# The 64 cache-copy transfers move from ScalarE's DMA queue into SyncE's, between the weight pieces

## The chip, the cores and the metric

One core of a Trainium2 chip runs the kernel. The metric is device time in microseconds (us) of one execution; lower is better. The engines are PE (TensorE, matrix products), DVE (VectorE), ACT (ScalarE), POOL (GpSimd) and SP (SyncE, which here only issues transfers). [...] In the profile, q1 is the queue that SP fills, q10 the one that ACT fills, and q0 the one that POOL fills.

## The reference

One inference step of one decoder layer on 256 prompt tokens and 8 sample tokens (264 in all), in float32: an input projection to queries, keys, values and pooling channels; dilated window attention (the 8 samples attend to a cache of 2048 positions); multi-scale pooling; an output projection; cross-attention into 256 memory tokens; and a mixture of 32 experts, two of them for each token. What matters here is that the sample's window caches are also an output: the step returns each cache shifted by one position, with the new key or value at its end.

```python
kcat = jnp.concatenate([cache_k, k_new], axis=1)      # (8, 2049, 12, 64)
vcat = jnp.concatenate([cache_v, v_new], axis=1)
...
return ..., kcat[:, -wb:], vcat[:, -wb:]              # win_k_sample, win_v_sample: rows 1 to 2048
```

So 2047 rows of 3072 bytes have to be copied from input to output for each of 8 samples and for keys and values: 100.6 MB read and as many written, from DRAM to DRAM. They feed nothing else in the kernel; only the kernel's end waits for them.

## The kernel before, in words

**Stages.** The work runs in this order: memory keys and values (weight pieces CK and CV), input projection (seven pieces IN0 to IN6 of w_in, 512 columns each; the last two and a half give the pooling channels), window attention of the prompt interleaved with those channels, the samples' attention, pooling (piece POOLW), output projection (four pieces of w_out, called W0 to W3 here, 512 columns each), cross-attention (piece CQ for its queries, piece CO for its output), the router, and then the 32 experts one after another, each with 4 MB of gate and up weights twice (two halves) and 4 MB of down weights. What stands ahead of the first expert is called the front here.

**Weight pieces.** A piece is 4096 KB and goes into one of two slots of `ring` in turn. `big(i)` (line 408 on) is SP's step for piece i: wait until PE has used piece i-2 (`piece_used`), then issue one DMA (line 428) that fills the slot. SP does this in program order, with small stores and loads in between, each behind its own wait. A DMA of one queue is worked off behind those that were issued into that queue before it.

**Copy parts.** `cache_part` cuts each of the 16 caches into four parts (three of 512 rows, one of 496 and a rest of 15 rows in a DMA of its own), 64 parts in all. Each part is one DMA from DRAM to DRAM, 16 strands of 32 rows. Before the change it is a function of ACT's program (line 1223 on) and is called from many places there, behind a copy or an activation: two at the first memory keys, one at every fourth transposition of x, one or two at each input column block, one at each of the 16 tiles of the output projection (`tile_square`, then `cache_part`, then the KT8 copy), eight in the cross-attention, five in CO's output tiles. Its DMAs are issued on lines 1235 and 1237. They signal `copied`, which only SP's last lines wait for.

**The samples' keys.** After the input projection's first columns DVE normalises the sample's queries and keys (`head_norm`, `qk_normed`); SP stores them to DRAM (lines 458 and 459, semaphore `sample_stored`); POOL, which waits for that store, then loads for each of 8 samples the strided key rows and the broadcast query (`key_rows`: lines 560 to 563 and 570). DVE multiplies and reduces them (`sample_scores`, lines 1639 and 1640). DVE's order is fixed: sample 0, sample 1, sample 2, and then five rounds of one softmax pair (`enter`, line 1665 on), one more sample and one `normalise`. PE's `turn_probs` waits for `normalise`.

**The query weights.** When CQ has landed, DVE scales it in place in four steps (line 1781, `wq_scaled`) while PE works on the last tiles of the output projection; PE's first product of the cross-attention (line 917) waits for all four.

Of the kernel before, what the change touches and what calls it, by code (L numbers as in the profile page):

```python
# [20 lines left out]
NB = 8  # L21
# [9 lines left out]
WB = 2048  # L31
# [117 lines left out]
def hybrid_decoder_layer(nc, a):  # L149
    with ExitStack() as ctx:  # L150
# [226 lines left out]
        def a_at(name, j=0):  # L377
            return nth(A_ORDER, name, j)
# [31 lines left out]
        def _(sp):  # L410
# [18 lines left out]

            for t in range(2):  # L430
                sp.dma_start(memr[:, t], a["mem_prompt"][0, P * t:P * t + P]).then_inc(mem_landed[t], 16)
# [7 lines left out]
            for w, lo, n in (("w_rg", 0, NG), ("w_re", NG, NE)):  # L439
                sp.dma_start(wr[:, :, lo:lo + n], a[w][0].rearrange("(k p) n -> p k n", p=P)).then_inc(router_landed, 16)  # L440
            sp.dma_start(b36[:, NG:36], a["b_re"].to_broadcast([P, NE])).then_inc(router_landed, 16)

            big(IN0)
# [6 lines left out]
                .then_inc(bias_landed, 16)  # L450
            big(IN0 + 1)
            sp.wait_ge(mk_normed, 3)
            sp.dma_start(a["mem_k_prompt"][0, 0].rearrange("(t p) h e -> p t (h e)", p=P), mk).then_inc(mem_stored, 16)
            sp.dma_start(a["mem_v_prompt"][0, 0].rearrange("(t p) h e -> p t (h e)", p=P), mv).then_inc(mem_stored, 16)
            for i in range(IN0 + 2, IN0 + 5):
                big(i)
            sp.wait_ge(qk_normed, 1)
# [6 lines left out]
            big(IN0 + 5)  # L464
            sp.wait_ge(a_freed, a_at("sin", 4))
# [15 lines left out]
            for i in range(WOUT + 1, CO + 1):  # L481
                big(i)

# [30 lines left out]
            sp.dma_start(down1[0], w1[:, 0:2]).then_inc(dn1_landed, 16)  # L514
            piece_used(sp, CO)
# [694 lines left out]
        def _(act):  # L1210
# [13 lines left out]
            parts = 0  # L1224

            def cache_part(n=1):

                nonlocal parts
                for _ in range(n):
                    b, kv, q = parts // 8, parts // 4 % 2, parts % 4  # L1230
                    parts += 1
                    src = a[("cache_win_k", "cache_win_v")[kv]][0, b, 1:WB].rearrange("s h e -> s (h e)")
                    dst = a[("win_k_sample", "win_v_sample")[kv]][0, b, 0:WB - 1].rearrange("s h e -> s (h e)")
                    if q == 3:
                        act.dma_start(dst[2032:WB - 1], src[2032:WB - 1]).then_inc(copied, 16)
                    r = slice(512 * q, 512 * q + 512 if q < 3 else 2032)
                    act.dma_start(dst[r].rearrange("(j e) n -> e j n", e=16), src[r].rearrange("(j e) n -> e j n", e=16))\
                        .then_inc(copied, 16)
# [36 lines left out]
            cache_part(2)  # L1275
            for k in range(KT):
                freed(copy(xT[:, k, :], filled("x")[:, 0:TOK]))
                if k % 4 == 3:
                    cache_part()
# [7 lines left out]
            cache_part(2)  # L1287
            for pair in range(2):
                freed(copy(mkT[:, 2 * pair:2 * pair + 2, :].rearrange("p j t -> p (j t)"), filled("mk")[:, :]))
            cache_part(2)  # L1290

            for n in range(5):
                width = 512 if n < 4 else 256
                if n == 3:
                    act.wait_ge(a_freed, na)
                    act.wait_ge(v_freed, v_at("in", 2))
                    for done, t in enumerate((2, 0, 1)):
                        if done:
                            act.wait_ge(qk_normed, done)
                        head_squares(z, t, P if t < 2 else NB, 2 * AW, sq, 2 * H)  # L1300
                freed(copy(z[:, 0, 512 * n:512 * n + width], filled("in")[:, 0:width]))
                cache_part((2, 2, 2, 1, 0)[n])
# [4 lines left out]
                cache_part((2, 2, 2, 1, 1)[n])  # L1307

            def channels(j):
                freed(copy(uT[:, j, PAD:UW], filled("u")[:, 0:TOK]))  # L1310
                if j not in (0, 6):
                    cache_part()
# [72 lines left out]
            for j in range(UT):  # L1385
                freed(nc.scalar.mul(mixP[:, j, :], filled("map")[:, 0:TOK], gT[:, 4 * KT + j:4 * KT + j + 1]))
                if j in (6, 9):
                    cache_part()
# [9 lines left out]
            for o in range(KT):  # L1398
                tile_square(o, v_freed, v_at("out", o), 0)
                cache_part()  # L1400
                freed(copy(KT8[:, o // 2, :, P * (o % 2):P * (o % 2) + P], filled("kT")[:, :].rearrange("p (h m) -> p h m", h=XH)))
# [25 lines left out]
            cache_part()  # L1427
            query_square(1)
            cache_part()
            query_root(0)  # L1430
            cache_part()
            query_square(2)
            cache_part()
# [3 lines left out]
            cache_part()  # L1437
# [3 lines left out]
            cache_part()  # L1441
# [5 lines left out]
            cache_part()  # L1447
# [13 lines left out]
            cache_part()  # L1461
# [16 lines left out]
            for o in range(KT):  # L1478
                tile_square(o, co_added, o + 1, KT - 1)
                if o in (0, 3, 6, 9, 12):  # L1480
                    cache_part()
                if o >= 6 and o % 4 == 2:
                    rows_back((o - 6) // 4)
# [4 lines left out]
            assert parts == 8 * NB, parts  # L1488
# [604 lines left out]
```

## Time and profile before

| | |
|---|---|
| median of 3 runs | 1555.86 us (1551.88 to 1565.65) |
| the profiled execution's own time | 1556.78 us |
| its span in the profile | 1555.0 us |
| mean granted TensorE clock | 0.93 |
| PE busy, share of the span | 80% |
| DMA traffic | 608.85 MB, mean 392 GB/s |
| PE's first product of the first expert starts at | 624.71 us |

The span is the time between the first and the last instruction that the profile shows; the execution's own time is 1.8 us longer. A transfer's row gives the issue; its landing is told as the time from the issue until its semaphore is complete.

### The profile page before, as it was taken

What the parts mean: (1) busy time and instruction counts of PE and PEld (TensorE: products, weight loads), DVE (VectorE), ACT (ScalarE), POOL (GpSimd) and SP (SyncE); (2) the same over time, 40 slices, a digit from 0 to 9 for tenths busy, and PEclk for the clock granted to TensorE, in tenths of its full rate; (3) what the DMA queues carried; (4) which work ended last, traced back from release to release, by engine and by line L of the source; (5) the groups of instructions that cost most, each with busy time, mean ns of one, the idle gap of its engine ahead of it and who ended that gap; (6) DMA issues with size and microseconds to landing.
All of it is one profiled execution on the core that took longest, in us unless ns stands there. A gap on an engine that the chain in (4) does not pass through costs nothing.

```text
span 1555.0 us, 23502 instructions
## 1 busy us (share of the span) xinstructions
PE 1249.6 (80%) x10063; PEld 648.6 (42%) x10063; DVE 501.3 (32%) x1042; ACT 194.1 (12%) x465; POOL 59.6 (4%) x111
## 2 busy tenths in 40 slices
PE   7989999999999997786776766776776776677677
PEld 4444468766878764332222222222322222222222
DVE  2300165740103314333323323323332432332333
ACT  3200012311111323010000000000000000000000
POOL 2000022221100000000000000000000000000000
PEclk9999999998999998899998898899898998999898
DMA  9999999979998998799999999999999999999997
GB/s 355 367 367 363 307 329 391 363 256 389 380 398 327 368 403 314 323 400 426 428 426 425 427 427 424 427 427 425 427 427 425 426 429 425 425 428 428 423 428 311
DMA packets 114030, 608.85 MB, mean 392 GB/s; under 512 B 11198, under 2 KB 14421, under 8 KB 79785
## 3 DMA queue, kind: packets, MB, share of 16 engines
q1 hardware_dynamic: 72027, 479.04, 74.8%
q10 hardware_dynamic: 34550, 100.80, 17.9%
q0 software_dynamic: 7408, 28.37, 5.2%
q8 instruction: 34, 0.56, 0.1%
q14 instruction: 11, 0.09, 0.0%
HBM read 603.16 MB, written 106.18 MB: 456 GB/s over the span
## 4 chain that ended last, share of the span: by engine, by line
DMA 51%; PE 42%; DVE 2%; issue 1%; ACTq 1%; SPq 1%; ACT 1%; POOL 0%; DVEq 0%
DMA ring<-in_w_e_up_dram 46%; PE pb L1135 10%; PE pb L654 10%; PE pb L740 4%; PE pb L899 4%; DMA ring<-in_w_out_dram 2%; PE pb L917 2%; PE pb L682 2%; DMA ring<-in_w_cq_dram 2%; PE pb L1026 1%; PE pb L660 1%; SPq L489 1%; DMA ring<-Z 1%; PE pb L858 1%; PE pb L868 1%
## 5 line engine op out<-in xcount | busy, mean ns | idle before, releaser
L1135 PE MATMUL pb<-ring,xT 128*32 128x256 f32 x4096 | 311.5, 471 | 196.6 <-DMA ring<-in_w_e_up_dram 191.2
L1135 PEld LDWEIGHTS pb<-ring,xT 128*32 128x32 f32 x4096 | 154.1, 134 | 377.1 <-DMA ring<-in_w_e_up_dram 240.7
L2012 DVE TENSOR_TENSOR Z<-pb,Z 128x512 f32<-128x512 f32 x248 | 153.6, 681 | 339.7 <-PE pb L1090 339.7
L654 PE MATMUL pb<-ring,hreg 128*128 128x512 f32 (+1 forms) x320 | 128.5, 562 | 4.0 <-issue 4.0
L1165 PE MATMUL pb<-ring,xT 128*32 128x512 f32 x960 | 109.2, 595 | 0.0
L1090 PE MATMUL pb<-xT 32*128 32x512 f32 x744 | 102.9, 623 | 0.0
L1066 PE MATMUL pb<-Z,xT 128*32 128x512 f32 (+1 forms) x768 | 95.1, 609 | 3.0 <-DVE xT L1990 3.0
L654 PEld LDWEIGHTS pb<-ring,hreg 128*128 128x128 f32 x320 | 61.4, 193 | 68.0 <-issue 66.3
L899 PE MATMUL pb<-hreg,ring 128*128 128x264 f32 x320 | 78.7, 404 | 2.8 <-DMA ring<-in_w_out_dram 2.8
L740 PE MATMUL pb<-hreg,ring 128*128 128x264 f32 x320 | 75.3, 395 | 0.2 <-DMA ring<-in_w_in_dram 0.2
L1506 ACT ACTIVATE xT<-pb 128x128 f32<-128x128 f32 x32 | 8.9, 277 | 523.9 <-PE pb L1135 523.9
L899 PEld LDWEIGHTS pb<-hreg,ring 128*128 128x128 f32 x320 | 62.7, 200 | 14.1 <-DMA ring<-in_w_out_dram 3.3
L740 PEld LDWEIGHTS pb<-hreg,ring 128*128 128x128 f32 x320 | 61.2, 193 | 12.6 <-ACT Z L1333 1.3
L2036 DVE TENSOR_SCALAR xT<-xT 128x128 f32<-128x128 f32 x32 | 7.3, 227 | 155.1 <-ACT xT L1506 155.1
L2009 DVE TENSOR_TENSOR Z<-pb,Z 128x512 f32<-128x512 f32 x31 | 21.4, 691 | 99.1 <-PE pb L1090 99.1
L1165 PEld LDWEIGHTS pb<-ring,xT 128*32 128x32 f32 x960 | 28.1, 109 | 54.5 <-issue 53.9
L899 PE MATMUL pb<-Z,ring 128*128 128x264 f32 x192 | 45.3, 386 | 0.0
L1143 PE MATMUL pb<-ident,xT 128*128 128x128 f32 x32 | 10.5, 328 | 40.0 <-DVE xT L2042 40.0
L1066 PEld LDWEIGHTS pb<-Z,xT 128*32 128x32 f32 (+1 forms) x768 | 18.6, 108 | 54.4 <-issue 50.7
L1074 PE MATMUL pb<-ident,xT 128*128 128x128 f32 x128 | 20.2, 280 | 25.3 <-ACT xT L1497 25.3
L1770 DVE TENSOR_TENSOR xT<-pb,xT 128x264 f32<-128x264 f32 x16 | 6.9, 431 | 103.4 <-PE pb L899 103.4
L899 PEld LDWEIGHTS pb<-Z,ring 128*128 128x128 f32 x192 | 36.5, 190 | 6.2
(331 smaller groups left out, 1121.9 us busy)
## 6 DMA issues: line engine op xcount, KB each, us to landing
ring<-in_w_e_gate_dram SPq DMA_DIRECT2D x63, 2048.0 KB, 19.0
ring<-in_w_e_up_dram SPq DMA_DIRECT2D x63, 2048.0 KB, 23.5
ring<-in_w_e_down_dram SPq DMA_DIRECT2D x30, 4096.0 KB, 22.1
out_win_k_sample_dram<-in_cache_win_k_dram ACTq DMA_DIRECT2D x24, 1536.0 KB, 14.8
out_win_v_sample_dram<-in_cache_win_v_dram ACTq DMA_DIRECT2D x24, 1536.0 KB, 14.3
ring<-in_w_in_dram SPq DMA_DIRECT2D x7, 4096.0 KB, 29.7
ring<-in_w_out_dram SPq DMA_DIRECT2D x4, 4096.0 KB, 33.2
out_win_k_sample_dram<-in_cache_win_k_dram ACTq DMA_DIRECT2D x8, 1488.0 KB, 15.5
```

Of the source, the lines that this page charges most:

```text
L654: last = mm(bk[:, 0:n], xt[:, k, tile * P:tile * P + P], w[:, k, 0:n], start=(k == 0), stop=(k == KT - 1))
L682: last = mm(bk[:, :], hmT[:, k, tile * P:tile * P + P], wk(CK)[:, k, :], start=(k == 0), stop=(k == KT - 1))
L740: last = mm(bk[:, 0:TOK], w[:, k, :], hT[:, k, :], start=(k == 0), stop=(k == KT - 1))
L899: last = mm(bk[:, 0:TOK], w[:, k, :], mix(k), start=(i == 0), stop=(i == KT - 1))
L917: last = mm(bk[:, 0:TOK], wk(CQ)[:, k, XD * h:XD * h + XD], xT[:, k, :], start=(k == 0), stop=(k == KT - 1))
L1066: last = mm(pb[0][32 * c:32 * c + 32, :], pick[0:n, t, :], xn[0:n, t, 512 * c:512 * c + 512], start=(t == 0), stop=(t == 2))
L1074: last = nc.tensor.transpose(pb[0][:, P * j:P * j + P], xe[:, P * j:P * j + P], ident[:])
L1090: last = mm(out, GT[r, cols], yo[r, :], start=True, stop=True)
L1135: last = mm(pb[1][32 * c:32 * c + 32, 0:256], XT[:, k % 4, 32 * (k // 4):32 * (k // 4) + 32], w[:, :, k8, P * c:P * c + P], start=(k == 0) ...
L1165: last = mm(pb[3][32 * c:32 * c + 32, :], aT[:, 32 * f:32 * f + 32], w[f][:, 512 * c:512 * c + 512], start=(f == 0), stop=(f == 3))
L2009: last = V.tensor_tensor(x3s, banks[0][:, :], x3s, ALU.add)
L2012: last = V.tensor_tensor(d, banks[c][:, :], d, ALU.add)
```

## The change

`cache_part` moves unchanged from ACT's program into SP's, so that its DMAs are issued by SP. ACT's calls go. SP calls it at 15 points: two parts ahead of IN0, five ahead of IN1, five, five, five and three behind IN1 to IN4, four each behind IN5 and IN6, three ahead of W0, five each behind W1 to W3, four each behind CQ and CO, and the last five behind the first expert's first weights. Order of the parts, their size and shape, and the semaphore stay.

```diff
@@ SP @@
+            def cache_part(n=1):
+                ...
+                    if q == 3:
+                        sp.dma_start(dst[2032:WB - 1], src[2032:WB - 1]).then_inc(copied, 16)
+                    r = slice(512 * q, 512 * q + 512 if q < 3 else 2032)
+                    sp.dma_start(dst[r].rearrange("(j e) n -> e j n", e=16), src[r].rearrange("(j e) n -> e j n", e=16))\
+                        .then_inc(copied, 16)
...
+            cache_part(2)
             big(IN0)
...
+            cache_part(5)
             big(IN0 + 1)
...
+            cache_part(5)
             for i in range(IN0 + 2, IN0 + 5):
                 big(i)
+                cache_part((5, 5, 3)[i - IN0 - 2])
             sp.wait_ge(qk_normed, 1)
             sp.dma_start(qs_dram[:, :], z[0:NB, 2, 0:AW]).then_inc(sample_stored, 16)
...
             big(IN0 + 5)
+            cache_part(4)
...
             big(IN0 + 6)
+            cache_part(4)
...
+            cache_part(3)
             big(WOUT)
...
             for i in range(WOUT + 1, CO + 1):
                 big(i)
+                cache_part(5 if i < CQ else 4)
...
             sp.dma_start(down1[0], w1[:, 0:2]).then_inc(dn1_landed, 16)
+            cache_part(5)
             piece_used(sp, CO)
             gate_up(0, 0, 1)
@@ ACT, one of many places @@
             for o in range(KT):
                 tile_square(o, co_added, o + 1, KT - 1)
-                if o in (0, 3, 6, 9, 12):
-                    cache_part()
```

SP's order about the store of the samples' queries, before: three pieces (IN2 to IN4) stand ahead of the store (`sample_queries`), and IN5 behind it. A name left of the arrow is written, one right of it read; `in_w_in_dram` is w_in.

```order
L428 DMA ring<-in_w_in_dram 128x16x512 x3
L458 DMA sample_queries<-Z 8x768
L459 DMA out_win_k_sample_dram<-Z 8x768
L462 DMA out_win_k_prompt_dram<-Z 128x2x768
L428 DMA ring<-in_w_in_dram 128x16x512
```

The same place in the changed kernel, from IN4 to IN5 (`16x32x768` is a copy part, `16x31x768` a short one, `16x720` its rest):

```order
L428 DMA ring<-in_w_in_dram 128x16x512
L443 DMA out_win_v_sample_dram<-in_cache_win_v_dram 16x32x768
L441 DMA out_win_v_sample_dram<-in_cache_win_v_dram 16x720
L443 DMA out_win_v_sample_dram<-in_cache_win_v_dram 16x31x768
L443 DMA out_win_k_sample_dram<-in_cache_win_k_dram 16x32x768
L478 DMA sample_queries<-Z 8x768
L479 DMA out_win_k_sample_dram<-Z 8x768
L482 DMA out_win_k_prompt_dram<-Z 128x2x768
L428 DMA ring<-in_w_in_dram 128x16x512
```

Three parts now stand between IN4 and the store, and 22 more ahead of IN4.

SP's order from the last pieces of the output projection to the first expert weights, before:

```order
L428 DMA ring<-in_w_out_dram 128x16x512 x3
L428 DMA ring<-in_w_cq_dram 128x16x512
L428 DMA ring<-in_w_co_dram 128x4x2048
L489 DMA ring<-in_w_e_gate_dram 128x4096
L489 DMA ring<-in_w_e_up_dram 128x4096
```

The same place in the changed kernel, from W3 to CO:

```order
L428 DMA ring<-in_w_out_dram 128x16x512
L443 DMA out_win_v_sample_dram<-in_cache_win_v_dram 16x32x768
L441 DMA out_win_v_sample_dram<-in_cache_win_v_dram 16x720
L443 DMA out_win_v_sample_dram<-in_cache_win_v_dram 16x31x768
L443 DMA out_win_k_sample_dram<-in_cache_win_k_dram 16x32x768 x3
L428 DMA ring<-in_w_cq_dram 128x16x512
L441 DMA out_win_k_sample_dram<-in_cache_win_k_dram 16x720
L443 DMA out_win_k_sample_dram<-in_cache_win_k_dram 16x31x768
L443 DMA out_win_v_sample_dram<-in_cache_win_v_dram 16x32x768 x3
L428 DMA ring<-in_w_co_dram 128x4x2048
```

Five parts stand between W3 and CQ (as many behind W1 and W2), and four between CQ and CO.

ACT's order where CO's first output tiles are squared, before (`L1243` with `Z<-xT` or `psm<-xT` squares a tile, `L1462` and `L1464` hand on the samples' values):

```order
L1424 COPY hreg<-pb 128x256
L1237 DMA out_win_k_sample_dram<-in_cache_win_k_dram 16x32x768
L1462 COPY Z<-pb 128x128
L1424 COPY hreg<-pb 128x256
L1464 COPY hreg<-pb 128x4x8
L1243 ACTIVATE Z<-xT 128x264
L1235 DMA out_win_k_sample_dram<-in_cache_win_k_dram 16x720
L1237 DMA out_win_k_sample_dram<-in_cache_win_k_dram 16x31x768
L1243 ACTIVATE psm<-xT 128x264 x3
```

The same place in the changed kernel:

```order
L1423 COPY hreg<-pb 128x256
L1453 COPY Z<-pb 128x128
L1423 COPY hreg<-pb 128x256
L1455 COPY hreg<-pb 128x4x8
L1254 ACTIVATE Z<-xT 128x264
L1254 ACTIVATE psm<-xT 128x264 x6
```

The issues are gone from between ACT's computations; nothing else in ACT's order has moved.

## Rows read from the trace of the kernel before

**Rows 1.** The page's fourth part: the chain that ended last, by engine.

```profile
DMA 51%; PE 42%; DVE 2%; issue 1%; ACTq 1%; SPq 1%; ACT 1%; POOL 0%; DVEq 0%
```

**Rows 2.** Windows: stretch, length; busy us per engine; last PE clock, DMA share, GB/s.

```profile
41.00:197.00 156.00, 152.03 (x744) 74.08 (x743) 29.16 (x50) 15.79 (x41) 0.00 (x0) 0.98 1.00 351
...
640.00:1500.00 860.00, 611.63 (x6374) 234.66 (x6372) 284.79 (x587) 61.62 (x147) 0.00 (x0) 0.90 1.01 425
...
80.00:100.00 20.00, 16.03 (x37) 7.16 (x36) 3.42 (x3) 1.07 (x2) 0.00 (x0) 0.83 1.01 334
```

**Rows 3.** Chain in order of time (start us, us, what): the first expert's first products.

```profile
624.71 8.81 PE pb L1135 x128
```

**Rows 4.** DMA issues: count, KB each, median us to landing.

```profile
out_win_k_sample_dram<-in_cache_win_k_dram ACTq DMA_DIRECT2D x24, 1536.0 KB, 14.8
```

**Rows 5.** Queues from 60 to 70 us: packets, MB, share of 16 engines.

```profile
q10 hardware_dynamic: 804, 2.40, 60.8%
q1 hardware_dynamic: 804, 1.63, 42.2%
```

**Rows 6.** Queues: total of 160 to 165; q10 of 180-190, 520-530, 580-590 us.

```profile
DMA packets 987, 2.03 MB, mean 407 GB/s; under 512 B 5, under 2 KB 5, under 8 KB 987
...
q10 hardware_dynamic: 1039, 3.10, 101.3%
...
q10 hardware_dynamic: 1111, 3.31, 101.3%
...
q10 hardware_dynamic: 1075, 3.20, 100.5%
```

**Rows 7.** Chain in order of time, first pieces: IN0 from 86.06, later columns 174.39.

```profile
82.09 3.97 issue
86.06 17.02 PE pb L654 x32
...
174.39 27.66 PE pb L654 x64
```

**Rows 8.** DMA issues from 48 to 49 us: IN0, KB, us to landing.

```profile
ring<-in_w_in_dram SPq DMA_DIRECT2D x1, 4096.0 KB, 37.6
```

**Rows 9.** Timelines of POOL and DVE: start, us, line, xcount [idle before, releaser].

```profile
204.87 0.54 POOL L560 DMA_DIRECT2D ring<-in_cache_win_k_dram  x1 [194.01 <-DMA out_win_k_sample_dram<-Z]
...
206.92 0.57 POOL L570 DMA_DIRECT2D Z<-sample_queries  x1
...
220.24 2.55 DVE L1639 TENSOR_TENSOR ring<-ring,Z 128x2304 f32<-128x2304 f32 x1
...
240.15 2.56 DVE L1639 TENSOR_TENSOR ring<-ring,Z 128x2304 f32<-128x2304 f32 x1 [4.18 <-DMA Z<-sample_queries]
...
253.40 0.29 DVE L1665 CUSTOM_DVE_ANT_0 Z<-pb,ring 128x128 f32<-128x128 f32 x1 [8.11 <-PE pb L769]
```

**Rows 10.** The tile sample_queries: time of its transfers to landing.

```profile
DMA to landing us min/median/max: 6.1/9.5/14.8
```

**Rows 11.** PE's waits up to 640 us: total, times, longest.

```profile
PE pb L899 <- DMA ring<-in_w_out_dram: 2.8, 2, 2.5
...
PE pb L868 <- DMA ring<-Z: 2.2, 1, 2.2
```

**Rows 12.** SP's timeline at W1 (first row), then the chain at CQ.

```profile
363.33 69.93 SPq L428 DMA_DIRECT2D ring<-in_w_out_dram  x3
...
463.65 25.74 DMA ring<-in_w_cq_dram
...
499.05 14.51 PE pb L917 x64
```

**Rows 13.** Timelines of ACT and PE about 560 us.

```profile
556.41 9.60 ACTq L1235 DMA_DIRECT2D out_win_k_sample_dram<-in_cache_win_k_dram  x1
...
553.23 0.33 PE L997 MATMUL pb<-ident,Z 128*128 128x128 f32 x1 [0.95 <-ACT Z L1462]
...
569.05 0.64 PE L1006 MATMUL pb<-xT,wr 128*36 128x264 f32 x2 [1.96 <-DVE xT L1851]
```

More of the change, by code:

```diff
@@ L428, in big @@
                 sp.dma_start(dst, src).then_inc(w_landed[i % 2], 16)
+            parts = 0
+            def cache_part(n=1):
+                nonlocal parts
+                for _ in range(n):
+                    b, kv, q = parts // 8, parts // 4 % 2, parts % 4
+                    parts += 1
+                    src = a[("cache_win_k", "cache_win_v")[kv]][0, b, 1:WB].rearrange("s h e -> s (h e)")
+                    dst = a[("win_k_sample", "win_v_sample")[kv]][0, b, 0:WB - 1].rearrange("s h e -> s (h e)")
+                    if q == 3:
[3 more added lines that the diff above has]
+                        .then_inc(copied, 16)
             for t in range(2):
@@ L514, in _ @@
             sp.dma_start(down1[0], w1[:, 0:2]).then_inc(dn1_landed, 16)
+            cache_part(5)
+            assert parts == 8 * NB, parts
             piece_used(sp, CO)
@@ L1222, in freed @@
                 ins.then_inc(a_freed, 1)
[L1224 to L1238, printed above, removed]
             def square(out, src, **kw):
@@ L1274, in _ @@
             freed(nc.scalar.mul(mk[:, 0, :], filled("ck")[:, :], st[:, 21:22]))
-            cache_part(2)
             for k in range(KT):
                 freed(copy(xT[:, k, :], filled("x")[:, 0:TOK]))
-                if k % 4 == 3:
-                    cache_part()
             act.wait_ge(a_freed, a_at("ck"))
@@ L1286, in _ @@
             freed(nc.scalar.mul(mv[:, 0, :], filled("cv")[:, :], st[:, 21:22]))
-            cache_part(2)
             for pair in range(2):
                 freed(copy(mkT[:, 2 * pair:2 * pair + 2, :].rearrange("p j t -> p (j t)"), filled("mk")[:, :]))
-            cache_part(2)
             for n in range(5):
@@ L1301, in _ @@
                 freed(copy(z[:, 0, 512 * n:512 * n + width], filled("in")[:, 0:width]))
-                cache_part((2, 2, 2, 1, 0)[n])
                 bk, w = filled("sin"), width // 4
@@ L1306, in _ @@
                 freed(last)
-                cache_part((2, 2, 2, 1, 1)[n])
             def channels(j):
                 freed(copy(uT[:, j, PAD:UW], filled("u")[:, 0:TOK]))
-                if j not in (0, 6):
-                    cache_part()
             def channel_rows(first, end):
@@ L1386, in _ @@
                 freed(nc.scalar.mul(mixP[:, j, :], filled("map")[:, 0:TOK], gT[:, 4 * KT + j:4 * KT + j + 1]))
-                if j in (6, 9):
-                    cache_part()
             freed(copy(z[:, :, 0:2 * TOK].rearrange("p g (i t) -> p g i t", i=2)[:, :, :, SEQ:TOK],
@@ L1399, in _ @@
                 tile_square(o, v_freed, v_at("out", o), 0)
-                cache_part()
                 freed(copy(KT8[:, o // 2, :, P * (o % 2):P * (o % 2) + P], filled("kT")[:, :].rearrange("p (h m) -> p h m", h=XH)))
@@ L1426, in _ @@
             query_square(0)
-            cache_part()
             query_square(1)
-            cache_part()
             query_root(0)
-            cache_part()
             query_square(2)
-            cache_part()
             query_root(1)
@@ L1436, in _ @@
             cross_exps(0)
-            cache_part()
             cross_turned(0)
@@ L1440, in _ @@
             nc.scalar.activation(st[:, 26:27], st[:, 25:26], ACT.Sqrt)
-            cache_part()
             query_square(3)
@@ L1446, in _ @@
             cross_turned(1)
-            cache_part()
             cross_exps(3)
@@ L1460, in _ @@
             cross_value(2)
-            cache_part()
             freed(copy(osb, filled("xsvals")[:, 0:XD]))
@@ L1479, in _ @@
                 tile_square(o, co_added, o + 1, KT - 1)
-                if o in (0, 3, 6, 9, 12):
-                    cache_part()
                 if o >= 6 and o % 4 == 2:
@@ L1487, in _ @@
             rows_back(3)
-            assert parts == 8 * NB, parts
             act.wait_ge(exp_in, 1)
```

## Prediction

> **What bounds the kernel now.** I read the chain's shares first: it is about half DMA and half PE [rows 1], which are two stages, not a mixture. The windows part them [rows 2]. From 640 to 1500 us the DMA share is 1.01 at 425 GB/s while PE is busy for 612 of 860 us: the experts are bound by their weights, which the change does not touch. In the front, for which the stretch from 41 to 197 us stands here, PE is busy for 152 of 156 us: the front is bound by PE. But the DMA share there is 1.00 as well, at only 351 GB/s. So the DMA engines have next to no time left in the front, and anything that makes them less efficient turns up as late data. The expert stage begins with PE's product at 624.71 us [rows 3], and everything behind it runs at the weights' pace; so the change in time is the shift of that one moment. I work out this shift on the profiled execution (1556.78 us, 0.9 us above the median of the runs, which is within their spread).
>
> **What a part costs in either queue.** A part is 1536 KB, 1.573 MB [rows 4]. Where ACT's queue ran alone, it moved 3.10, 3.31 and 3.20 MB in 10 us, a mean of 3.20 at a share of 1.0 [rows 6]; so a part alone takes 4.9 us. A weight piece is 4096 KB, 4.194 MB [rows 8]; at the 407 GB/s of a stretch that was nearly all weights [rows 6] it takes 10.3 us. From 60 to 70 us both ran side by side, with 804 packets each: 2.40 MB of copies and 1.63 MB of weights [rows 5]. Alone these would have taken 2.40/1.573 x 4.9 = 7.5 and 1.63/4.194 x 10.3 = 4.0 us, together 11.5; they took 10. Two queues side by side thus save 1.5 us in each 1.53 parts, 1.0 us a part. In one queue a part is worked off behind its piece and not beside it, so this saving goes, except beside POOL's transfers. No row shows parts in SP's queue; the bounds are 3.9 us a part (nothing lost) and 5.1 (the slowest of the three stretches), and I take 4.9, to which the lone queue is nearest.
>
> **IN0 earlier: -7.2 us, until the next step.** Before, IN0 took 37.6 us to land [rows 8], and PE stood 3.97 us for it; the products behind the gap took 17.02 us, where the later ones take 27.66/2 = 13.83 [rows 7]. In the 20 us about the gap the granted clock averaged 0.83 [rows 2], between its two levels of 1.2 and 2.4 GHz: PE had stood and then went on slowly, which cost 3.2 us more. IN0 was issued at 48 us [rows 8], behind small loads that shared the engines with ACT's first parts; as these now come later, I estimate 43 us for the changed kernel. There IN0 lands behind two parts by 43 + 2 x 4.9 + 10.3 + 2 = 65, so both costs go.
>
> **The samples' queries later: +9.3 us in all.** SP's store of the queries now stands behind 25 parts and five pieces in one queue. From about 43 us: 25 x 4.9 = 122.5, 5 x 10.3 = 51.5, and 6.4 for the bias rows and two stores (2.6 MB at 407 GB/s): 223, with 2 us for the landing 225 to 226. A piece and its five parts are 34.8 us of transfers, more than PE's 27.66 us of products for a piece [rows 7] and the samples' few us beside them, so the queue does not run dry. (The pieces themselves stay ahead of PE: IN4, the last, lands three parts ahead of the store, at 211, and PE wants it when DVE takes IN3's last columns, just ahead of 220.24 [rows 9].) Before, the store had released POOL at 204.87 [rows 9]: 21 us earlier. Behind POOL stands the whole chain of samples. The first query load is issued 2.05 us after POOL's start [rows 9] and takes a median of 9.5 us [rows 10]; so the first product on DVE, at 220.24 before [rows 9], comes at 226 + 2 + 9.5 = 237.5. Two samples at 5.1 us each (two operations of 2.55) end at 247.7; the third, asked for when the first is done (242.6), comes at 242.6 + 0.5 + 2 + 9.5 = 254.6 and ends at 259.7. Then the softmax begins, at 253.40 before, where DVE had stood 8.11 us for PE [rows 9]. So the third sample's end, before at 240.15 + 5.1 = 245.3 [rows 9], shifts by 14.4; DVE's 8.11 take up most of it, and 6.3 are left. PE waits for this softmax, so whatever it gained at IN0 it stands here: the 7.2 us are gone, the shift is +6.3, and a stand of 13 us will be followed by slow products as at IN0, +3: +9.3.
>
> **Values and output projection: -4.8.** Between IN6 and W1 only seven parts stand, and none behind W0, so POOL's value rows compete with less; PE's wait for them, 2.2 us, and the 2.8 us for late pieces of w_out [rows 11] can go, since each piece is now worked off ahead of its parts. W1 is issued at 363.33 [rows 12] + 9.3 - 2.2, say 370.5.
>
> **CQ later: +8.5.** In line are W1, W2, W3 and CQ with 15 parts: 4 x 10.3 + 15 x 4.9 = 114.7. POOL's 15 loads of cached memory (128 x 2 x 512 floats each), 7.9 MB, take 19.3 us more and save 7.9/1.63 x 1.5 = 7.2 beside the parts: 126.8. CQ lands at 370.5 + 126.8 + 2 = 499.3, before at 463.65 + 25.74 = 489.39 [rows 12]. From there DVE needs 9.66 us of scaling until PE's first product at 499.05 [rows 12], so that comes at 509.0, +10. PE is through with the output projection only 9.3 - 4.8 = 4.5 us later than before, and stands: 5.5 us more for the wait and 3 for the slow products after it make the total shift 13.
>
> **ACT no longer stands: -2.9.** ACT's issue at 556.41 blocked it for 9.60 us; of the stands of ACT about this place PE felt 0.95 and 1.96 us [rows 13]. The other issues lie under PE. SP takes over 80 DMA issues (64 parts and 16 rests). What it has queued behind a blocked issue is the next piece, which waits for PE anyway, or one of the small stores counted above. The last five parts stand ahead of the second half of the first expert's weights: from CQ's landing at 499 there follow 13 parts (64 us) and 14.7 MB of weights (36 us at 407 GB/s), which reach 599. That half is issued after CO's last product, some 20 us ahead of 624.71 [rows 3] and 10 later than before, at about 614: nothing is lost there.
>
> **Sum:** +13 - 2.9 = +10, so 1556.8 + 10 = 1567 us.
>
> **Rivals.**
> *The front becomes bound by DMA outright (slower).* If a part costs 5.1 us and POOL's loads save nothing beside the parts, the store's 25 parts add 5 us, and the softmax shift is 11 + 3; W1 is issued at 375 and CQ lands at 375 + 41.2 + 76.5 + 19.3 + 2 = 514, PE's first cross product at 524 instead of 499. With the slow products and without ACT's stands this is +25: 1582.  For it: the DMA share of 1.00 before [rows 2]. Against it: 4.9 is the mean of three stretches, and POOL's packets do run beside others.
>
> *The queues' overlap costs nothing to give up (faster).* The rule is that only the order matters: a part costs 3.9 us in line too. Then the store lands near 43 + 98 + 51.5 + 6.4 + 2 = 201, no later than before; the 7.2 us of IN0, the 2.2 and 2.8 us and ACT's 2.9 are all gained, and CQ lands 15 us earlier than I have it, before DVE asks: -15, 1542. It decides if three parts and a piece take under 23 us in line. Against it: the three lone stretches [rows 6] beside the shared one [rows 5].
> The Trainium skill (DMA: Bandwidth & Descriptors, section "Rules for kernel authors") says that spreading DMAs over SP, ACT and GpSimd does not help bandwidth, as all run on the same 16 engines and interleave; it only saves issue time. By that rule this rival would be the likeliest. The trace does not agree: 403 GB/s side by side, 320 for the copies alone.
>
> *It makes no difference.* The store is late but DVE's slack takes all of it, and CQ lands as before because the order puts it ahead: the small gains of 2.9, 2.2 and 2.8 stay, less a few us: 1553.
>
> **How the numbers follow.** The forecast has a chance of 0.42, DMA-bound 0.25, overlap for nothing 0.18, no difference 0.15. The likeliest's own range is 1555 to 1580: the part's cost moves the store by 5 us and CQ by 3 or more either way. The range of 8 in 10 goes from 1545 to 1588 and leaves out the ends of the first two rivals. A measurement here tells about 1% (15.6 us) from no change. Slower by more than that: 0.25 and 0.12 of the forecast's 0.42, 0.37. Faster by more: the far end of one rival, 0.10. The rest, 0.53, lies within 1%.
>
> **What would show it.** Right: the stretches with parts alone in q1 run near 320 GB/s; IN0 lands before 70 us and PE's gap of 3.97 us is gone; POOL's first key rows start at 220 to 235 instead of 205, and PE stands about 10 us ahead of the first transposed probabilities; PE stands ahead of its first cross product, released by DVE's scaling after a CQ that landed near 500; no ACT issue blocks at 556. Wrong: q1 moves parts at 380 GB/s or more; POOL starts at 210 or before; or PE waits for weight pieces of w_in or for the first expert's second half, which I expect not to be late.

## The result, and the profile after

The changed kernel took 1577.11 us (median of 5 runs, 1572.96 to 1579.92) against 1555.86 (5 runs, 1551.88 to 1566.98). By these medians it is 21 us slower, where 11 had been forecast. The ratio on record is 1.0104, with an interval of [1.0064, 1.0145]; that is 16 us, between 10 and 23. The time lies in the forecast's range; whether the loss is above 1% the interval leaves open. The account below follows two profiled executions, of 1556.78 us before and 1578.18 after, and so a loss of 21 us; the runs of the kernel before alone lie 15 us apart.

The chain that ended last, by engine, on the page of the kernel after:

```profile
DMA 52%; PE 36%; SPq 7%; DVE 3%; issue 1%; ACT 1%; POOL 0%; DVEq 0%; POOLq 0%; ACTq 0%
```

Beside [rows 1], PE has fallen from 42 to 36% and SP's issuing has risen from 1 to 7%. The first expert's first products, which answer to [rows 3] (chain: start us, us, what), come 21.8 us later:

```profile
646.50 8.61 PE pb L1161 x128
```

The whole loss of this pair therefore lies ahead of this moment. The front up to it, in the kernel before (columns as in [rows 2]):

```profile
0.00:624.71 624.71, 586.12 (x3179) 394.05 (x3179) 188.79 (x394) 127.15 (x305) 59.59 (x111) 0.97 0.96 353
```

and in the kernel after:

```profile
0.00:646.50 646.50, 589.84 (x3179) 397.40 (x3179) 188.96 (x394) 125.85 (x305) 59.59 (x111) 0.95 0.96 341
```

353 GB/s over 624.71 us and 341 over 646.50 are both about 220.5 MB. The DMA share is how busy the core's 16 DMA engines were, which work off all queues. It reads 0.96 in both windows, but that is too coarse here. The transfers by queue in the same two windows (packets, MB, share of the 16 engines), first before:

```profile
q10 hardware_dynamic: 34486, 100.73, 44.5%
q1 hardware_dynamic: 36907, 91.05, 38.8%
q0 software_dynamic: 7408, 28.37, 12.9%
```

and after:

```profile
q1 hardware_dynamic: 70955, 191.67, 82.6%
q0 software_dynamic: 7408, 28.37, 12.7%
```

With 0.3 and 0.4% for small queues that is 96.5 and 95.7%, or 603 and 619 us of busy engines. So some 16 of the 21.8 us are the same bytes moved more slowly. Divided by the share, which gives the rate at a full share, it was 366 GB/s before and 356 after. The other 6 us are engines that stood idle longer. The waits below are the places at which PE felt both.

PE's waits in the front of the kernel after (who waits <- for what: us in all, times, longest):

```profile
PE pb L943 <- DVE ring L1769: 11.3, 1, 11.3
...
PE pb L925 <- DMA ring<-in_w_out_dram: 7.2, 1, 7.2
PE pb L804 <- DVEq L1668: 5.4, 1, 5.4
...
PE pb L766 <- DMA ring<-in_w_in_dram: 4.0, 1, 4.0
PE pb L866 <- DMA ring<-in_state_pool_dram: 3.2, 1, 3.2
```

How far PE's work is behind that of the kernel before, read from the same instruction in both timelines:

| place on PE | forecast | measured |
|---|---|---|
| IN0's products done | -7.2 | -3.7 |
| first probabilities and the slow products behind them | +9.3 | +9.7 |
| products of the pooling state | +9.3 | +14.8 |
| first tile of the output projection done | +7.1 | +7.9 |
| output projection done | +4.5 | +12.1 |
| first cross product | +10.0 | +23.1 |
| CO's stage begins | +13 | +25.3 |
| CO's last output product begins | +10 | +20.6 |
| first expert | +10 | +21.8 |

The samples' path, POOL's first key rows and DVE's first product (timelines, as [rows 9]):

```profile
226.69 0.54 POOL L586 DMA_DIRECT2D ring<-in_cache_win_k_dram  x1 [215.82 <-DMA out_win_k_sample_dram<-Z]
...
238.12 2.56 DVE L1627 TENSOR_TENSOR ring<-ring,Z 128x2304 f32<-128x2304 f32 x1 [21.49 <-DMA Z<-sample_queries]
```

Both are where the forecast had put them (226 and 237.5). Then the pooling state and CQ (chain):

```profile
301.64 7.03 SPq L428
308.71 25.29 DMA ring<-in_state_pool_dram
334.04 3.35 PE pb L866 x24
...
450.36 18.14 SPq L443
...
483.03 29.44 DMA ring<-in_w_cq_dram
...
522.13 16.69 PE pb L943 x64
```

CQ landed at 483.03 + 29.44 = 512.5, 23 us later than in [rows 12], and PE's cross product stands as far behind. SP itself stood 18.14 us in a single issue of a part; the one of [rows 13] on ACT took 9.60. An issue of SP at 410.50, ahead of which it had waited for PE, took 0.41 us. That the long ones wait for room in a full queue is inferred from this and was not tried.

### The profile page after: what moved, and what is told of

Same layout as the page of the kernel before. It is cut to its first block, busy times and chain, and to the rows that moved or that the text cites. A ratio compares the mean times of both kernels' runs of the same rounds, so it can differ in the third digit from the quotient of the medians.

```text
span 1576.4 us, 23502 instructions
## 1 busy us (share of the span) xinstructions
PE 1253.3 (80%) x10063; PEld 652.1 (41%) x10063; DVE 501.4 (32%) x1042; ACT 192.9 (12%) x465; POOL 59.6 (4%) x111
## 4 chain that ended last, share of the span: by engine, by line
DMA 52%; PE 36%; SPq 7%; DVE 3%; issue 1%; ACT 1%; POOL 0%; DVEq 0%; POOLq 0%; ACTq 0%
DMA ring<-in_w_e_up_dram 45%; PE pb L1161 10%; PE pb L680 5%; SPq L443 5%; PE pb L925 4%; PE pb L766 2%; PE pb L943 2%; DMA ring<-in_w_cq_dram 2%; PE pb L1052 2%; PE pb L708 2%; DMA ring<-in_state_pool_dram 2%; DMA Z<-sample_queries 1%; SPq L428 1%; DMA out_win_k_sample_dram<-Z 1%; SPq L513 1%
## 5 line engine op out<-in xcount | busy, mean ns | idle before, releaser
L943 PE MATMUL pb<-xT,ring 128*128 128x264 f32 x128 | 31.5, 408 | 12.8 <-DVE ring L1769 11.3
L1100 PE MATMUL pb<-ident,xT 128*128 128x128 f32 x128 | 20.6, 285 | 25.3 <-ACT xT L1485 25.3
```

The costliest lines, as they stand in the source:

```text
L943: last = mm(bk[:, 0:TOK], wk(CQ)[:, k, XD * h:XD * h + XD], xT[:, k, :], start=(k == 0), stop=(k == KT - 1))
```

## Experiments

All ratios are to the kernel before, run beside each of them on the same chip; its own median there was 1562 to 1565 us, so ratios and not times are to be compared with the 1.0104 of the change. Each trace is of one execution. How far two executions can differ, the run with the last five parts by SP shows: its order is that of the kernel before up to CO's output tiles, and yet PE came there 9.3 us later. Single waits and moments below are therefore good to some us at best.

| run | median us | ratio, 95% interval |
|---|---|---|
| store by POOL | 1578.12 | 1.0097 [1.0058, 1.0135] |
| pooling state by POOL | 1574.21 | 1.0092 [1.0058, 1.0125] |
| CQ ahead of five parts | 1564.62 | 1.0025 [1.0000, 1.0049] |
| all three | 1555.44 | 0.9950 [0.9918, 0.9982] |
| and four fewer ahead of IN4 | 1552.34 | 0.9930 [0.9897, 0.9963] |
| and 16 parts by ACT | 1553.78 | 0.9933 [0.9907, 0.9959] |
| before, last five parts by SP | 1559.06 | 0.9977 [0.9946, 1.0008] |
| before, and two fewer ahead of IN0 | 1556.56 | 0.9952 [0.9926, 0.9978] |

**What the second queue is worth, by itself.** Two kernels of transfers alone.

```diff
             for i in range(12):
                 piece(sp, i)
-                cache_part(sp, 4)
...
+        @block.scalar
+        def _(act):
+            cache_part(act, 48)
```

> A kernel of transfers alone: 12 weight pieces of 4096 KB (w_in, w_out, CQ) into five slots in turn and 48 copy parts of 1536 KB, all issued by SP, four parts behind each piece; everything else of the computation is left out. To be set beside the same transfers in two queues. Theory (side by side saves, in line this goes): 48 x 5.0 + 12 x 10.3 = 364 us from the first to the last transfer, at about 345 GB/s. Rival (only the order matters): as long as in two queues, within 2%.

> The same 12 pieces and 48 parts, the parts issued by ACT into its own queue and the pieces by SP; everything else is left out. Theory: with 1.0 us saved for each part that runs beside a piece, 364 - 48 = 316 us; if the pieces are through long before the parts, somewhat more, up to 330. Rival: as long as in one queue, 364, within 2%.

One queue (page: span, and packets, bytes, mean rate):

```profile
span 365.4 us, 91 instructions
...
DMA packets 50112, 125.83 MB, mean 344 GB/s; under 512 B 960, under 2 KB 960, under 8 KB 50112
```

Two queues:

```profile
span 318.9 us, 91 instructions
...
DMA packets 50112, 125.83 MB, mean 395 GB/s; under 512 B 960, under 2 KB 960, under 8 KB 50112
```

Each ran once. 46.5 us for 48 parts: 0.97 us a part, the 1.0 read from [rows 5, 6]. Whole pieces with four parts behind each cost more in one queue than in two. In the front of the kernel the price was far lower: 16 us of busy engines for 64 parts, a quarter of a us a part. Why it was lower was not tried; before, ACT's queue stood alone in some stretches [rows 6], and after, POOL's loads still ran beside the parts. The Trainium skill ("DMA: Bandwidth & Descriptors", section "Issuing engines are not separate DMA queues") says that issuing from several engines only saves a sequencer's issue time; here it gave 15% more bytes in the same time, with the same packets, and the measurement decides.

**Is it the second queue, or the mixture?** The same transfers in one queue, but each piece in quarters with a part behind each; and the parts alone, in two queues. These too ran once each, on another chip than the first two.

```diff
-            sp.dma_start(slot..., src).then_inc(landed[i % 5], 16)
+            for q in range(4):
+                sp.dma_start(dst[:, 4 * q:4 * q + 4], src[:, 4 * q:4 * q + 4]).then_inc(landed[i % 5], 16)
+                cache_part(sp, 1)
```

```diff
-                piece(sp, i)
-                cache_part(sp, 4)
+            cache_part(sp, 24)
...
+            cache_part(act, 24)
```

> The 12 pieces and 48 parts all in SP's queue as in the run with one queue, but each piece is cut into four loads of 1024 KB with one part behind each; everything else is left out. Theory (in one queue a part is worked off behind its piece, however fine the order): 360 to 367 us, as with whole pieces (365.4). Rival (the order was only too coarse): towards the 318.9 us of two queues, 320 to 335.

> The 48 copy parts alone, 24 issued by SP and 24 by ACT into their own queues, without any weight piece; everything else is left out. Theory (a part saves time only beside a transfer of another kind): 48 x 4.9 to 5.1 = 235 to 245 us, 310 to 320 GB/s, as in one queue. Rival (any second queue helps): 48 x 3.9 = 187 us, near 400 GB/s.

The finer line:

```profile
span 328.3 us, 127 instructions
...
DMA packets 50689, 125.84 MB, mean 383 GB/s; under 512 B 1536, under 2 KB 1536, under 8 KB 50688
```

The parts alone, in two queues:

```profile
span 253.3 us, 76 instructions
...
GB/s 208 306 343 311 320 351 298 351 325 348 312 339 337 328 319 331 329 310 342 331 303 336 339 318 320 332 317 309 308 338 312 331 345 294 348 333 183 52 43 23
```

My theory fell on the first and held on the second, though the 253.3 us lie above its 235 to 245: the last four of the 40 slices of the span, 25 us, moved little. Until then a second queue gave copies alone some 325 GB/s, hardly more than the 320 of ACT's lone queue [rows 6]. And one queue is nearly enough, if loads and copies alternate every 1 to 1.5 MB: 328.3 us, 37 of the 46.5 us back. At their rates apart (75.5 MB at 325 GB/s, 50.3 MB at 407 [rows 6]) the two kinds would have taken 356 us (an estimate). So what saves time is copies moving beside loads; whole pieces with four parts behind each keep them apart. The Trainium skill ("DMA: Bandwidth & Descriptors", section "Two DMAs through the same engine are not ordered") says that the descriptors of one queue start in order but are pipelined, with reading and writing in separate queues. This run's 383 GB/s in one queue fits that, but does not show it by itself.

**The store of the samples' queries.**

```diff
@@ SP @@
-            sp.wait_ge(qk_normed, 1)
-            sp.dma_start(qs_dram[:, :], z[0:NB, 2, 0:AW]).then_inc(sample_stored, 16)
...
@@ POOL, ahead of the wait for sample_stored @@
+            pool.wait_ge(qk_normed, 1)
+            pool.dma_start(qs_dram[:, :], z[0:NB, 2, 0:AW]).then_inc(sample_stored, 16)
...
```

> The changed kernel, but the two stores of the samples' queries and keys are issued by POOL into its own queue, as soon as they are normalised, and not by SP behind 25 parts. Theory (the late store is one of several transfers that stand late in SP's full queue): the store is issued near 194 us, POOL's key rows start at 200 to 207 instead of 226.69, and PE's wait of 5.39 us ahead of the probabilities goes; but the pooling state, which stands behind parts in the same queue, still lands near 332, so PE waits about 10 us there instead of 3.21, and the time falls by only 1 to 3 us: 1574 to 1576 against the 1577 of the changed kernel. Rival (the store is what costs): PE comes to the pooling state 8 us earlier, the state too, and the time falls by 8: 1569.

POOL's timeline, and below it two of PE's waits:

```profile
194.22 0.53 POOL L618 DMA_DIRECT2D sample_queries<-Z  x1 [183.37 <-DVE Z L1566]
...
200.84 0.56 POOL L582 DMA_DIRECT2D ring<-in_cache_win_k_dram  x1 [5.58 <-DMA out_win_k_sample_dram<-Z]
```

```profile
PE pb L680 <- DMA ring<-in_w_in_dram: 8.5, 1, 8.5
...
PE pb L766 <- DMA ring<-in_w_in_dram: 6.1, 1, 6.1
```

The samples start 26 us earlier, and PE's wait for the probabilities falls from 5.4 to 0.6 us. The two ratios, 1.0097 and 1.0104, with intervals of some 6 us to either side, can't tell a gain of 1 us from one of 8. The trace can: PE now stands for IN4 and IN6 instead, 14.6 us, and the first expert starts where it did (646.50):

```profile
646.55 8.84 PE pb L1161 x128
```

I had named the wrong place for the next wait (the pooling state), but the reason holds: remove one late transfer from a full queue and the next one is waited for.

**The pooling state.**

```diff
@@ SP @@
-            sp.dma_start(state[0:NB * HIST, :], ...).then_inc(state_landed, 16)
@@ POOL, behind the key rows @@
+            piece_used(pool, IN0 + 5)
+            pool.dma_start(state[0:NB * HIST, :], ...).then_inc(state_landed, 16)
```

> The changed kernel, but the load of the pooling state is issued by POOL into its own queue, ahead of the samples' value rows, and not by SP behind the parts after IN6. Theory: the state lands by 315 instead of 334, PE's wait of 3.21 us and the slow products after it go, W1 is issued 4 to 5 us earlier and CQ lands 4 to 5 us earlier; the time falls by 4 to 5: 1572 to 1573. Rival (SP's queue is the bound anyway): the wait goes, but PE waits as long for W0 or CQ, and the time stays at 1577.

PE's wait for the state is gone, and CQ lands at 477.56 + 29.53 = 507.1 instead of 512.5:

```profile
477.56 29.53 DMA ring<-in_w_cq_dram
```

The profile says 5 us (the first expert starts at 640.98), the ratios 2 (1.0104 to 1.0092) with intervals wider than either: the size is not settled.

**CQ ahead of five parts.**

```diff
-                cache_part(5 if i < CQ else 4)
+                cache_part((5, 5, 0, 4, 4)[i - WOUT - 1])
...
-            cache_part(5)
+            cache_part(10)
```

> The changed kernel, but the five parts between W3 and CQ stand behind the first expert's first weights with the last five (ten there). Theory: CQ is issued when its slot is free, near 472 instead of 483, with five parts (24 us) less ahead of it, and lands near 490 instead of 512.5; PE's wait of 11.28 us and the slow products after it go, the ten parts end near 620, before the first expert's second half is wanted: the time falls by 12 to 14, to 1563 to 1565. Rival (the DMA engines have no time left, so the parts are paid later): the first expert's weights come late by as much, and the time stays within 3 us of 1577.

The ratio falls from 1.0104 to 1.0025, some 12 us, as expected. PE's wait of 11.3 us for the scaled CQ is no longer there, and the first expert starts at 631.41 instead of 646.50:

```profile
631.41 8.85 PE pb L1161 x128
```

The ten parts at the end cost nothing that shows. The kernel after had left the engines idle there: from 597 to 623 us their share was 0.48.

**All three, and then four parts fewer ahead of IN4.** The first kernel has the edits of the store and of the pooling state, and the counts on the minus side here (the last line stands behind the first expert's first weights); the second has those on the plus side, and also 4 instead of 5 parts ahead of and behind IN1 and 4 instead of 3 ahead of W0:

```diff
-                cache_part((5, 5, 3)[i - IN0 - 2])
+                cache_part((4, 4, 3)[i - IN0 - 2])
...
-                cache_part((4, 4, 1, 5, 6)[i - WOUT - 1])
+                cache_part((4, 4, 2, 6, 6)[i - WOUT - 1])
...
-            cache_part(8)
+            cache_part(9)
```

> Store and pooling state by POOL, and the parts behind W1, W2, W3, CQ and CO and the first expert's first weights are 4, 4, 1, 5, 6 and 8 instead of 5, 5, 5, 4, 4 and 5. Theory (the changed kernel's loss is three waits for transfers that stand behind parts): the losses of 8, 5 and 14 us all go, the gain at IN0 of 3.7 is left, and the time is 1549 to 1555, at or just below the kernel before. Rival (in line the queue moves too little for the front, whatever the order): a wait for a weight piece takes the place of each, and the time is 1565 or more.

> As the run with store and pooling state by POOL and 4, 4, 1, 5, 6 and 8 parts, but with four parts fewer ahead of IN4 (2, 4, 4, 4, 4), where PE waited 20.3 us for IN4; they stand ahead of W0, of CQ (one more), of CO (one more) and behind the first expert's first weights. Theory (the DMA engines are the bound of the whole front, with little time left): PE's wait at IN4 goes, but the parts are paid later; only what the DMA engines still stood idle is gained, 0 to 8 us: 1547 to 1555, and the front moves 353 GB/s as before. Rival (the wait for IN4 is itself the loss): 20 us and the slow products after it are gained: 1533 to 1538.

All three together beat the kernel before by half a percent (0.9950). The front of that run (window up to the first expert):

```profile
0.00:623.50 623.50, 576.15 (x3180) 388.55 (x3180) 188.69 (x394) 125.65 (x305) 61.23 (x114) 0.97 1.00 353
```

Its longest wait of PE behind the start:

```profile
PE pb L681 <- DMA ring<-in_w_in_dram: 20.3, 1, 20.3
```

So part of the rival came true as well: a long wait for a weight piece took the place of the three, but the time did not follow it. The share has gone from 0.96 to 1.00. 353 GB/s at a share of 1.00 is no better than the changed kernel's 341 at 0.957 (356 for a full share; the kernel before has 366): what was lost by the line is still lost, and the idle engines' time pays for it. All profiles divide this way: 364 to 366 GB/s for a full share in the three with 57 parts or more in ACT's queue, 353 to 357 in the seven with 48 or more in SP's. And though PE stood 20.3 us for IN4, taking four parts away from there gained 2 thousandths (0.995 to 0.993), which is within the intervals, and not 20 us. The trace of the second kernel shows where the rest went (window up to the first expert, then PE's first expert products):

```profile
0.00:614.70 614.70, 583.78 (x3179) 392.05 (x3179) 189.07 (x394) 125.74 (x305) 61.23 (x114) 0.97 1.00 353
```

```profile
614.72 5.23 PE L1162 MATMUL pb<-ring,xT 128*32 128x256 f32 x64 [0.60 <-DVEq L1950]
624.95 5.23 PE L1162 MATMUL pb<-ring,xT 128*32 128x256 f32 x64 [5.00 <-DMA ring<-in_w_e_up_dram]
```

The wait for IN4 is gone and the first expert starts 8.8 us earlier, at the same 353 GB/s. But then PE stands 5.0 us for the first expert's second half, ahead of which nine parts lie in the queue (eight in the first kernel), and the second expert's first products, at 640.79, come only 2 us earlier than in the first kernel (642.76). The parts were paid later, as the theory had it. This second kernel, at 0.993, is the fastest of this study, together with the next.

**The copies beside W1 to CQ again.** That kernel, with the 16 parts from W1 to behind CQ issued by ACT, one at each output tile:

```diff
@@ ACT @@
                 tile_square(o, v_freed, v_at("out", o), 0)
+                cache_part()
@@ SP @@
-                cache_part((4, 4, 2, 6, 6)[i - WOUT - 1])
+                if i == CO:
+                    parts += 16
+                    cache_part(6)
```

> As the run with four parts fewer ahead of IN4, but the 16 parts from W1 to behind CQ are issued by ACT, one at each output tile as in the kernel before, and so run beside W0 to CQ in a second queue; 33 parts stand in SP's queue ahead of W0 and 15 behind CO and the first expert's first weights. Theory (two queues save up to 1.0 us a part): from W1's issue to CQ's landing the DMA engines move 390 GB/s or more instead of some 375, and the time falls by 5 to 10 us below the 1552 of that run: 1542 to 1547. Rival (in the kernel the saving is too small to count, POOL's loads being beside the parts anyway): 1552 within 3 us.

Windows of that run, from W1's issue to CQ's landing, and two stretches of it:

```profile
360.50:488.60 128.10, 121.97 (x577) 103.25 (x569) 12.14 (x30) 14.31 (x29) 10.85 (x15) 0.99 0.98 371
...
397.00:470.00 73.00, 70.63 (x337) 60.12 (x336) 7.73 (x20) 10.08 (x20) 6.48 (x9) 1.00 1.01 389
...
470.00:488.60 18.60, 18.60 (x90) 15.90 (x89) 0.77 (x2) 1.01 (x2) 0.00 (x0) 1.00 0.88 345
```

A miss: no time was gained (0.9933 against 0.9930). The middle runs at 389 GB/s, near the 390 expected, but the stretch as a whole at 371, as the engines' share falls to 0.88 at its end. The edit did two things, however: six of the 16 parts had stood behind CQ in line and now ran beside it. CQ landed at 488.6, where the run before it has 476.2, and PE stood for it, which it had not done there:

```profile
PE pb L946 <- DVE ring L1789: 7.1, 1, 7.1
```

The first expert starts at 621.48 instead of 614.72, though without the 5.0 us of wait for its second half. So this run doesn't tell whether the second queue saved anything; parts beside W0 to W3 alone were not tried.

**Parts of the change alone, on the kernel before.**

```diff
@@ ACT, CO's squares @@
-                if o in (0, 3, 6, 9, 12):
-                    cache_part()
@@ SP @@
             sp.dma_start(down1[0], w1[:, 0:2]).then_inc(dn1_landed, 16)
+            cache_part(5)
```

> The kernel before, with only the last five parts (those at CO's squares, where ACT stood 9.60 us) issued by SP behind the first expert's first weights. Theory (PE felt 2.9 us of ACT's stands): PE's waits of 0.95 us for ACT and 1.96 us for the normalised columns go, the first expert's first product comes 2 to 3 us earlier than at 624.71, and the ratio to the kernel before is 0.998. Rival (the five parts in SP's queue hold up the first expert's weights, or the stands had slack): the first product comes at 624 to 626 and the ratio is 1.000 or more.

From the product that starts CO's stage to the last one of it (chain), in the kernel before:

```profile
540.45 3.62 PE pb L975 x64
...
597.83 1.99 PE pb L1026 x8
```

and with the five parts in SP's queue:

```profile
549.75 3.62 PE pb L992 x64
...
602.43 1.99 PE pb L1043 x8
```

57.4 and 52.7 us: 4.7 less, where 2.9 was expected; the kernel after has the same 52.7 (565.72 to 618.39). The first expert, expected at about 622, starts at 630.53 in this execution, which was 9.3 us behind already at CO's start (PE had stood 3.4, 3.1 and 5.6 us for pieces of w_in, against 4.0 and 0.2 in the kernel before); less these 9.3 it would be 621.2. The ratio, 0.9977, is what was expected, but its interval reaches 1. The second run moves two parts more, from ahead of IN0:

```diff
@@ ACT, first memory keys @@
-            cache_part(2)
@@ SP, behind down1[0] @@
-            cache_part(5)
+            cache_part(7)
```

> The kernel before, with two of the ten parts that ACT issues ahead of IN0's landing (those at the first memory keys) and the last five issued by SP behind the first expert's first weights; the other 57 stay in ACT's queue. Theory (the queues side by side keep their saving; of IN0's late landing two parts, some 7 us, go): IN0 lands by 80, PE's wait of 3.97 us and its slow products go, the first expert's first product comes near 616 instead of 624.71, the front moves more than 353 GB/s, and the ratio to the kernel before is 0.994. Rival (the DMA engines are full; the seven parts at the end are paid there): the first product stays at 623 or later and the ratio is 0.998 to 1.002.

Its ratio is 0.9952, near the 0.994 expected, but not by the way expected. The front (to 620 us) moved 350 GB/s, not more; the profiled execution, the slowest of its ten, has the first expert at 628.11, so that its trace doesn't show where the gain lies; and PE's wait went from IN0 to IN1:

```profile
PE pb L671 <- DMA ring<-in_w_in_dram: 4.2, 1, 4.2
```

## Why the prediction was right, and where it was short

**The cause was right.** A part in line costs about what it costs alone. Between the landings of IN2, IN3 and IN4 (144.2, 180.7, 215.8 us) the queue worked off five parts and a piece twice, in 36.5 and 35.1 us (windows of the kernel after):

```profile
144.20:180.70 36.50, 36.50 (x206) 17.82 (x205) 4.83 (x7) 1.62 (x5) 0.00 (x0) 1.00 1.03 365
180.70:215.80 35.10, 35.10 (x202) 16.89 (x200) 18.08 (x19) 6.62 (x11) 0.00 (x0) 1.00 1.01 351
```

Less 10.3 for the piece that is a mean of 25.5/5 = 5.1 us a part, the upper bound of the step on the part's cost; 4.9 was taken. The kernel of transfers in one queue gives (365.4 - 12 x 10.3)/48 = 5.0. But the queue had moved more in those 71.6 us (columns as in the result's rows by queue):

```profile
q1 hardware_dynamic: 9943, 25.58, 102.0%
```

Ten parts and two pieces are 24.1 MB. So when the last bytes of a piece land, transfers behind it are under way already, and by the rate of this stretch (358 GB/s) a part took 4.7. What I said to go with the cost, that one queue works a part off behind its piece and not beside it, is thus not strict even for whole pieces, and the finer line shows that it does not hold for small ones.

**IN0 earlier: half right.** IN0 landed at 43.3 + 20.9 = 64.2 (65 forecast), and the wait and the slow products went. 3.7 us were gained and not 7.2, because PE's granted clock fell in the stretch ahead of it instead (two windows of 5 us; the one from 53 to 58 has 0.50, the lower level):

```profile
50.00:55.00 5.00, 5.00 (x19) 2.70 (x18) 1.14 (x3) 1.99 (x5) 0.00 (x0) 0.71 1.00 327
55.00:60.00 5.00, 5.00 (x9) 2.34 (x9) 4.68 (x12) 0.00 (x0) 0.00 (x0) 0.60 1.06 402
```

**The samples' queries: right in time, wrong in part of its mechanism.** 226.69 and 238.12 us came out as worked out, and so did the shift, +9.7 for +9.3. But "the pieces themselves stay ahead of PE" failed, and with it one of the signs of being wrong came true: PE stood 4.0 us for a piece of w_in (IN5). The shift did not grow by it, because the samples' chain on DVE set when the probabilities came; PE, later by this and by the smaller gain at IN0, only waited less for them (5.4 us instead of 13). The probabilities themselves came 6.9 us later (6.3 forecast), the rest is slow products (3 forecast). The store alone, taken out of the line, showed the next piece just behind it.

**Values and output projection: the step that failed.** From +9.3 the shift was to fall to +4.5 at the end of the output projection, because fewer parts compete there. It rose by 5.0 at the pooling state, which stands behind IN6's four parts and POOLW and which I had not worked out. It then did fall, by 6.9 to the first tile, but less by the waits than by the clock: before, PE had stood for the value rows and went on slowly (10.04 us for the first tile, 0.66 granted from 365 to 380), and after, that tile took 7.21. And W3, which I had counted ahead of its need, came late (7.2 us of wait). At the end it stood at +12.1. Mostly because of the state W1 was issued at 377.4 instead of 370.5.

**CQ: mis-sized.** From W1's issue to CQ's landing 128.8 us were forecast, 135.1 measured. The rate was the forecast's: its 48.2 MB in 128.8 us are 374 GB/s, and 375 were measured. But SP's queue moved more in this time than the 40.4 MB of four pieces and 15 parts that I had counted in it:

```profile
q1 hardware_dynamic: 16985, 42.47, 86.7%
```

The 2.1 MB above that are parts from behind CQ, which moved before the last of CQ had landed; with POOL's (8.08 MB for 7.9) they make up about the 6.3 us at this rate. These 6.3 and W1's 6.9 are the 13 us by which CQ's landing was off, and with it the first cross product (+23.1 for +10.0).

**ACT no longer stands: mis-sized** the other way, -4.7 for -2.9 (+25.3 to +20.6). Between the first cross product and CO's start the slow products behind the wait had added 2.2 where 3 was forecast, and 1.2 more came between CO's last output product and the first expert.

**The rivals.** "The overlap costs nothing" is refuted by the two kernels of transfers, for whole pieces; the finer line shows that in one queue nearly all of the cost can be had back by the order. "No difference" is refuted by the interval. "The front becomes bound by DMA outright" gave 1582, which is nearer than 1567 to the median, and farther by the ratio (1572). Its moments for W1's issue (375), CQ's landing (514) and the first cross product (524) are near the 377.4, 512.5 and 522.1 measured, but partly by another way: it has the store 5 us later, which did not happen, and does not have the pooling state. Its conditions, 5.1 us a part and nothing saved beside POOL's loads, are not shown either. What it says of the front is borne out: the store and IN4 runs show waits that only change their place. The signs that ACT's issue at 556 blocks no more, and that the first expert's second half isn't late, came out.

## What to carry to other kernels

Where the DMA engines are full, price a change of queues over the whole stretch first, by the bytes of each kind and their rates, and only then by single waits. Here an estimate from [rows 4] to [rows 6], 64 parts at 4.9 to 5.1 us and the other 120 MB at 407 GB/s, gives 608 to 621 us of busy engines for the changed front; 619 were measured, against 603 before. The 341 GB/s could not have been known ahead. Copies from DRAM to DRAM are cheapest beside loads into SBUF, in a second queue or, as far as transfers alone show it, in one queue with both cut to 1 or 1.5 MB and alternated; whole 4 MB pieces with five parts behind each give that away. And a wait removed in a full queue comes back at the next transfer, unless idle time of the engines is what one fills.

## What was not expected of the hardware

One queue with the two kinds alternating at 1 to 1.5 MB moved 383 GB/s, nearly the 395 of two queues, against 344 with 4 MB pieces. It was not tried in the whole kernel. The granted clock averaged 0.71 and 0.60 from 50 to 60 us and was at its lower level, 1.2 GHz, from 53 to 58, although PE showed no gap there or just ahead, on the same instructions that ran at 1.00 in the kernel before; why is open.
